# Plain fp32 matmuls in four column tiles of 32, placed between the passes of the split part

### What is the reference?

```python
h = rmsnorm(x, norm_gain) @ w_in                 # (L, 2048) @ (2048, IN_WIDTH)
u, z_a, q, k, v, z_b, g_a, g_b = split(h)
g = gelu(S5(u));  o = band_attention(q, k, v)
br_a = g * sigmoid(g @ w_glu + b_glu) * silu(z_a)
br_b = o * silu(z_b)
mixed = sigmoid(g_a) * (br_a @ w_out_a) + sigmoid(g_b) * (br_b @ w_out_b)
y = x + mixed @ w_o
```

### What was edited?

Each plain matmul of 128 stationary columns becomes four of 32 columns, each to its own 32 partitions of the same PSUM bank. In a pair the eight plain matmuls m = 0 to 7 are no longer behind the six passes: a pass stands ahead of each of them but m = 2 and m = 6. The products and their sums are the same. Plain parts outside pairs get the tiles alone.

```diff
+TC = 32
@@ def w_mm(i, m)
-                ins = mm(ps[:, bank_of(name), OWN * tile:OWN * tile + OWN], raw[i % RAWS][:, P * m:P * m + P], a[:, kt],
-                         start=kt == 0, stop=kt == last - 1)
+                for c in range(0, P, TC):
+                    ins = mm(ps[c:c + TC, bank_of(name), OWN * tile:OWN * tile + OWN],
+                             raw[i % RAWS][:, P * m + c:P * m + c + TC], a[:, kt], start=kt == 0, stop=kt == last - 1)
                 if m == 7:
                     ins.then_inc(w_used, 1)
@@ def pair(i)
                 x_begin(i)
                 w_begin(i + 1)
-                for m in range(6):
-                    x_mm(i, m)
                 for m in range(8):
+                    if m not in (2, 6):
+                        x_mm(i, (0, 1, 0, 2, 3, 4, 0, 5)[m])
                     w_mm(i + 1, m)
```

### What does the profiler show before the change?

How to read it: one execution, slowest core, us unless ns; L and a number is a source line. 1 busy time by engine, 2 the same in 40 slices (tenths; PEclk the granted TensorE clock), 3 DMA queues, 4 the chain that set the end, 5 groups by cost and what they waited for, 6 DMA issues and landing times.

```text
span 482.9 us, 8632 instructions; the slowest of 8 cores (473.2 to 482.9 us)
## 1 busy us (share of the span) xinstructions
PE 452.0 (94%) x3520; PEld 390.4 (81%) x3520; DVE 318.4 (66%) x599; ACT 221.1 (46%) x317; POOL 25.6 (5%) x47
## 2 busy tenths in 40 slices
PE   0899999999999979999999899999998997999994
PEld 0899889999898968979897568888697885688873
DVE  4899499433599758952754479989794449854441
ACT  4994143422375224631656673277333536533330
POOL 1110000000001100000001030000000000000000
PEclk9999599999999989999999899999998998999997
DMA  8997999995986988759756988899986997999980
GB/s 220 318 319 154 240 266 290 263 268 163 270 259 171 249 187 234 249 149 269 234 180 183 238 291 276 245 311 325 289 265 196 321 312 240 326 320 339 321 324 27
DMA packets 41895, 121.95 MB, mean 253 GB/s; under 512 B 12720, under 2 KB 13040, under 8 KB 41728
## 3 DMA queue, kind: packets, MB, share of 16 engines
q1 hardware_dynamic: 39376, 113.62, 78.6%
q0 software_dynamic: 2480, 7.78, 6.2%
HBM read 117.36 MB, written 4.01 MB: 251 GB/s over the span
## 4 chain that ended last, share of the span: by engine, by line
PE 82%; DMA 9%; ACT 3%; DVE 2%; issue 2%; SPq 0%; POOL 0%; ACTq 0%
PE ps L507 26%; PE ps L540 25%; PE ps L432 21%; DMA raw<-in_wts 7%; PE ps L570 3%; DMA x_rawB<-in_xB 2%; PE ps L621 2%; PE ps L582 2%; DVE w_lo L1006 1%; ACT w_hi L760 1%; PE ps L692 1%; ACT S L851 1%; PE ps L701 1%; PE ps L636 0%; PE ps L678 0%
## 5 line engine op out<-in xcount | busy, mean ns | idle before, releaser
L760 ACT ACTIVATE w_hi<-raw 128x1024 fp32r<-128x1024 f32 x124 | 130.8, 1057 | 209.2 <-DMA raw<-in_wts 192.6
L1006 DVE TENSOR_TENSOR w_lo<-raw,w_hi 128x1024 fp32r<-128x1024 f32 x124 | 150.6, 1223 | 106.1 <-ACT w_hi L760 104.6
L540 PEld LDWEIGHTS ps<-x_own,raw 128*128 128x128 f32 x768 | 93.3, 193 | 5.6 <-issue 0.3
L540 PE MATMUL ps<-x_own,raw 128*128 128x80 f32 x768 | 92.0, 273 | 0.0
L507 PE MATMUL ps<-w_hi,x_hiB 128*80 128x512 f32 x128 | 54.4, 425 | 0.2 <-DVE w_lo L1006 0.2
L507 PE MATMUL ps<-w_lo,x_hiB 128*80 128x512 f32 x128 | 51.4, 402 | 0.0
L507 PE MATMUL ps<-w_hi,x_loB 128*80 128x512 f32 x128 | 51.4, 402 | 0.0
L432 PE MATMUL ps<-x_hiB,w_hi 128*128 128x264 f32 x128 | 37.3, 291 | 13.7 <-DVE w_lo L1006 13.7
L432 PE MATMUL ps<-x_hiA,w_hi 128*128 128x264 f32 x128 | 37.3, 292 | 0.0
L432 PE MATMUL ps<-x_loB,w_hi 128*128 128x264 f32 x128 | 37.0, 289 | 0.0
L432 PE MATMUL ps<-x_hiB,w_lo 128*128 128x264 f32 x128 | 37.0, 289 | 0.0
(11 more groups left out here) (346 smaller groups left out, 686.6 us busy)
## 6 DMA issues: line engine op xcount, KB each, us to landing
raw<-in_wts SPq DMA_DIRECT2D x204, 512.0 KB, 6.6
x_rawB<-in_xB SPq DMA_DIRECT2D x4, 528.0 KB, 13.7
x_rawA<-in_xA SPq DMA_DIRECT2D x4, 528.0 KB, 14.2
u_scr<-ev POOLq DMA_DIRECT2D x8, 264.0 KB, 5.6
ub<-u_scr SPq DMA_DIRECT2D x32, 66.0 KB, 5.8
f_scr<-fsb POOLq DMA_DIRECT2D x1, 1024.0 KB, 12.7
cst<-in_c_in POOLq DMA_DIRECT2D x1, 1024.0 KB, 9.3
bias<-f_scr POOLq DMA_DIRECT2D x2, 384.0 KB, 11.0
```

The lines of the kernel that those rows point to most:

```text
L540: ins = mm(ps[:, bank_of(name), OWN * tile:OWN * tile + OWN], raw[i % RAWS][:, P * m:P * m + P], a[:, kt], start=kt == 0, stop=kt == last - 1)
L760: A(w_hi[k % HIS][:], raw[i % RAWS][:], ACT.Copy).then_inc(w_hi_done, 1)
L1006: v.tensor_tensor(w_lo[i % RAWS][:], raw[i % RAWS][:], w_hi[NTH[i] % HIS][:].bitcast(F32), ALU.subtract).then_inc(w_split, 1)
```

### What were the times without the change?

| | before |
|---|---|
| time, median of 3 | 485.8 us (484.04 to 486.04) |
| the profiled execution's own time | 484.92 us |
| its span on the slowest core | 482.9 us |
| PE busy | 452.0 us, 94% (3520 instructions) |
| PEld busy | 390.4 us, 81% |
| DVE busy | 318.4 us, 66% |
| ACT busy | 221.1 us, 46% |
| DMA, mean of the span | 121.95 MB, 253 GB/s |
| chain that ended last | PE 82%, DMA 9%; L507 26%, L540 25%, L432 21% |
| mean TensorE clock granted, this core | 0.970 |
| one record of L540, mean (PE, PEld) | 273 ns, 193 ns |
| one record of L507, mean (PE, PEld) | 402 to 425 ns, 152 to 154 ns |

### What happened to the run time?

Change in run time: +24.3%.

The kernel with the change takes 605.7 us (602.2 to 609.5; the profiled execution 602.5), against 484.9 us for the kernel before in the same runs. The time here and in the experiments is the median of all executions, and the ratio to the kernel before is taken only from those in which neither die ran long at a lower clock than the other: 1.243, 95% interval 1.236 to 1.250. It is 24% slower.

The account below looks back on a forecast made before the run. TensorE was taken to set the pace, DMA close behind. Pairs add 98 us and weight loads 20 to 30; parts outside pairs give back 7 and holes perhaps 25: about +90 us, predicted 575 us, range 510 to 625.

Parts of the forecast that it names:

- Direction: Whole kernel: slower, chance 0.85, because changes between wide stationary operands and column tiles drain the array; faster 0.12, same 0.03.
- The price of a trip: Pairs: 0.34 us per round trip, six a pair, 2.0 us less 0.6 saved: 1.4 us longer, 98 us over 68 pairs.
- weight loads that can't hide: Split passes in pairs: a third to a half of each 0.15 us weight load shows, adding 20 to 30 us.
- The saving of the tiles: Plain parts: 140 ns for four tiles against 217 for one matmul, about 0.61 us a part, 49 us over 80 parts.
- What the waits for weights give back: TensorE's holes for weights, one of 9.62 us: perhaps 25 us given back.
- 12 plain parts outside pairs: Plain parts with tiles but no passes between: they give back 7 us.
- The other side of the forecast: Whole kernel: gaps belong to task Y, loads hide, about 22 of 49 us left once DMA limits: 464 us; faster 0.12.

### Why was the prediction right, and where it missed?

**Main cause.** Each change between a stationary operand of 80 columns and column tiles leaves TensorE without new starts for a while, 0.29 to 0.31 us for there and back (a "trip"), and the change put six such trips into each of 68 pairs, where a pair is a split part (six passes) and a plain part. With the same tiles and one trip in a pair the kernel took 491.0 us; with the same six-fold placement and no tiles it took 488.8 us; with two trips 501.4 us; with both, 605.7 us, against 485 to 487 for the kernel before. Neither half of the change costs more than 1%. Together they cost 24%. By the estimate worked out below, the trips at full clock are 78 us, and a granted clock of 0.50 that stayed through such pairs is 50 us more.

**Direction: right, and for the reason given.** The prediction said that leaving and entering tiles empties the array, read from the two gaps of about 0.2 us around the one task that already used tiles of 32, and forecast 575 us with a range of 510 to 625. The measured 605.7 us lies inside. The Trainium skill says the same in TensorEngine Tiling (Array Packing), "Tiling Modes": changing the tiling mode, and not just the tile, drains the TensorE. The traces agree: 0.39 us from a pass to the tiles behind it against 0.23 us from pass to pass, and no such step where the same placement ran with 128-column matmuls.

**The price of a trip: a little too high.** It was put at 0.34 us, with 20 to 30 us more for weight loads that can't hide. Measured, it is 0.29 us, and the load of the pass is already in it. A pair at full clock went from 3.13 to 4.28 us, 1.15 us longer where the prediction had 1.4 and the loads; over 68 pairs that is 78 us, not 118 to 128.

**The saving of the tiles: right.** Four tiles in place of one 128-column matmul were forecast to take 140 ns and not 217. With one trip, plain parts stand 2.79 us apart, six passes included: 1.39 + 1.13 + 0.27 for the trip.

**What the waits for weights give back: wrong.** The prediction read a DMA piece of 9.62 us in the chain of the kernel before as a hole, and took 25 us off for such holes. TensorE was busy for 9.84 of the 10 us from 450 to 460 there. Its idle time in front of split weights was 14.6 us before, 12.7 of them in one wait, and 12.9 us after; all its idle time was 30.9 us before and 36.0 after. The share of DMA in the chain fell from 9% to 3%, 25 us, but TensorE did not get them back: while these loads were on the chain it had other work.

**The step that was missing: the clock.** The sum had every stretch at full clock. With six trips in a pair the granted clock stayed at 0.50 (1.2 GHz) from about 55 to 100 us on every core, and on seven of eight again from about 430 to 500 us. A pair there takes 6.96 us and not 4.28. The one core that kept its full clock in the second stretch ended at 567.6 us, the slowest at 600.4, so this stretch cost about 33 us. The first, 45 us long, holds 45 / 6.96 = 6.5 pairs, at 2.68 us each 17 us more.

**The sum again, with what was measured.** It is an estimate: 485 us, 78 for the pairs, less 6 for the 12 plain parts outside pairs (at most 0.5 us each), and 50 for the clock give 607 us, against 605.7; the 5 us by which TensorE's idle time grew are left out. The forecast had the trips 40 to 50 us too high, 25 us taken off for waits that could not be shortened, and nothing for the clock. That these nearly cancel is luck; that the kernel got much slower, and by the trips, is not.

**What the trips have to do with the clock.** They do not bring it down. In all seven profiled kernels it falls at about 50 us, during or right behind 48 matmuls with a single moving column, and six-trip pairs ran at full clock elsewhere: from 350 to 400 us the slowest core did little else, at 1.00, and from 100 to 400 us every core had a mean of 0.98 to 1.00. What goes with six trips is that it stays down. In the kernel before, in the ones with one or two trips in a pair, and in the one with the new placement and wide matmuls, it was back at full speed by 70 us on all 40 cores. In the two kernels with six trips, tiles of 32 and of 64, it was at 0.50 from 60 to 96 us on all 16, though PE's own records covered the time. In the kernel before, passes stand in a row at these places; with six trips the clock came back only where matmuls without tiles stood in a row, at about 100 and about 506 us on the slowest core. The second fall follows 25 us in which that core's TensorE was busy for only 14.9 (17.4 on the core that escaped). What in the pairs keeps the clock low, and why one core escaped in the second stretch, is not shown.

**The other side of the forecast: half of it exists.** It gave 464 us if the trips cost nothing, DMA taking part of the gain. With one trip and tiles of 32 nothing was gained (491.0 us), since TensorE stood in holes in the middle of plain parts, 0.5 to 2.3 us long, for which the trace names no releaser. With one trip and two tiles of 64 the kernel took 475.3 us, 2.4% faster than before, with TensorE's work per part the same and half the plain records. The idle time ahead of plain matmuls for which no releaser is named fell from 17.3 to 1.5 us. So what kept the tiles of 32 from a gain is most likely the supply of instructions; that the holes fell with the number of records supports it, and no run changed the supply alone.

### What carries over to other kernels?

Column tiles can be worth having for plain fp32 with few moving columns (here 80, and 2.4% of the time with tiles of 64), but all work of one stationary shape has to stand together: count the changes of shape, and pay 0.3 us for each round trip. Take the widest tile that gives the gain, as each halving doubles the instructions. A DMA piece in the chain is a hole of the engine only if the engine's own row has idle time there, so look before you take it off. And put the granted clock into the sum: find where it falls already, and ask what the new order puts behind that place. Price two halves of a change apart and together: here each was near zero and the product of both was 120 us.

### What did the runs show of the hardware that was not expected?

- In plain fp32 with 80 moving columns, a record of 128 stationary columns starts 109 ns after the one before it (16 in 1.74 us), one of 64 columns after 39 ns at most (32 in 1.25 us, the last step into the passes included), one of 32 after 18 ns. A whole part takes 1.24 us in tiles of 32 and 1.25 us in tiles of 64, each with that last step, so two tiles of 64 and four of 32 need about the same: 140 ns by the 18 ns, for what one matmul of 128 does in 217.
- A fall of the granted clock to 0.50 behind 48 matmuls with one moving column lasted until 58 us in the kernel before and until about 100 us when pairs with six changes of shape came next, with PE's records covering the time in both.
- The holes of TensorE without a releaser stand 128 matmul records apart in the stretch of the kernel after where plain parts and task Y follow each other with no passes between (timeline of PE):

```profile
411.77 3.58 PE L542 MATMUL ps<-brb,raw 128*32 128x80 f32 x128 [3.29 <-issue]
417.05 1.24 PE L542 MATMUL ps<-brb,raw 128*32 128x80 f32 x59 [1.69 <-issue]
418.06 0.23 PE L703 MATMUL ps<-H,cst 128*32 128x80 f32 x1
418.11 0.25 PE L542 MATMUL ps<-brb,raw 128*32 128x80 f32 x3
418.13 1.38 PE L703 MATMUL ps<-H,cst 128*32 128x80 f32 x64
421.77 1.27 PE L703 MATMUL ps<-H,cst 128*32 128x80 f32 x59 [2.27 <-issue]
```

  From 411.77 to the next hole are 128 records, from 417.05 to the one after it 59 + 1 + 3 + 64 = 127. The instruction queue moved 28 packets before and 58 after, for 3840 more matmul records and as many weight loads: 7680 / 30 = 256 instructions for a packet, 128 matmul records with their loads. With tiles of 64 it is 10 packets for 2560 more, 256 again. So these holes come at the rhythm of the packets, and at 18 ns for a record a packet lasts about 2.3 us.
- A clock at half speed did not slow a six-trip pair twofold: 6.96 us against 4.28.
